# A hybrid decoder step with 32 experts: down projection skewed by one expert, rows scattered in one run on six PSUM banks, and another ending

## What was changed

The order of the matrices becomes gate 0, up 0, gate 1, up 1, down 0, gate 2, up 2, down 1, ..., gate 31, up 31, down 30, down 31: expert e's down product comes behind the up product of expert e+1. The scatter of expert e is one run of 18 products between gate and up of expert e+2; its three blocks go to the banks (6, 7), (3, 4) and (5), so that they don't wait for each other, and the gather behind up waits until VectorE has added them. Transposes of the tokens, of the slots and of the hidden rows stand behind down. The slots' matrices get five buffers in place of three. At the end, down 31 has the scatter of expert 30 in its middle, expert 31's rows are scattered as float32 in six products (no split in three parts), and `final_norm_w` is brought by a DMA broadcast to 128 partitions into a ring place that is free, in place of the 32 products. Everything behind the experts is written inside the branch for one round, ahead of the branch with further rounds. Warm-up products ahead of the experts are cut into narrower ones.

```diff
+    I_GATE, I_UP, I_DOWN = [0] + [3 * j - 1 for j in range(1, E)], [1] + [3 * j for j in range(1, E)], [3 * j + 4 for j in range(E - 1)] + [MATS - 1]
-        return (0, 1, 0, 1, 2)[(j - FIRST) % PER_LOOP]
+        return j % PER_LOOP
-    LAST = [0, 6, 3]
+    SCAT = [(6, 7), (3, 4), (5,)]
+    LAST = [(0, 1), (6, 7), (3,)]
...
-            with eng.If(rounds > 1):
+            with eng.If(rounds < 2):
+                ending()
+                eng.nop()
+            with eng.Else():
                 close_round(0)
...
+            def outputs():
+
+                sp.wait_ge(wUsed, 4 * NEXT + START)
+                sp.dma_start(fnw[0], A["final_norm_w"].partition_broadcast(128)).then_inc(fnwIn, 16)
+                for half in range(2):
+                    w = A["final_norm_w"][HALF * half:HALF * half + HALF]
+                    sp.dma_start(fnw[2][64 * half:64 * half + 64], w.partition_broadcast(64)).then_inc(fnwIn, 16)
...
+                        sigmoid(e)
+                        keep_rows(m, before)
+                        act.wait_ge(wUsed, r * (LPE * E) + it * (LPE * PER_LOOP) + used_after(I_DOWN, j - 1) + START)
+                        act.wait_ge(scatMM, before * 3 + START)
                         act.activation(ysb[0], ps[:, 2, :], ACT.Copy).then_inc(yHigh, 1)
-                        act.wait_ge(yRest, e + 1 + START)
+                        keep_slots(m, before * 3, buf(j + 1))
+                        keep_hidden(e)
+                        act.wait_ge(yRest, before + 1 + START)
                         act.activation(ysb[1], yrest, ACT.Copy).then_inc(yMid, 1)
...
+                def gate_up(e, m, col, j, used, rows=()):
+
+                    prepare(m, col)
+                    dve.wait_ge(wUsed, used + used_after(I_GATE, j) + START)
+                    TS(ga, ps[:, 0, :], LIMIT, None, ALU.min).then_inc(aDone, 1)
+                    dve.wait_ge(aDone, e + 1 + START)
+                    dve.wait_ge(sigDone, e + 1 + START)
+                    TT(gt, ga, gs, ALU.mult).then_inc(tDone, 1)
+                    if rows:
+                        add_rows(*rows)
+                    dve.wait_ge(wUsed, used + used_after(I_UP, j) + START)
+                    dve.wait_ge(hidTMM, e + START)
+                    TS(gu, ps[:, 1, :], LIMIT, -LIMIT, ALU.min, ALU.max).then_inc(uDone, 1)
...
-                    pe.wait_ge(accDone, e * 3 + b + START)
-                    for part in range(3):
-                        for half in range(2):
-                            to = ps[:, 6 + half, :] if b < 2 else ps[64 * half:64 * half + 64, 6, :]
+                    pe.wait_ge(accDone, e * 3 + START)
+                    for b, (t0, n) in enumerate(TOK):
+                        for part in range(3):
+                            for half in range(2):
+                                to = ps[:, SCAT[b][half], :] if b < 2 else ps[64 * half:64 * half + 64, SCAT[b][0], :]
...
+                    product(0, half_c(xgT), I_GATE[j], it, buf(j))
+                    if earlier:
+                        scatter(*earlier)
+                    pe.wait_ge(uDone, e + START)
+                    product(1, half_c(xgT), I_UP[j], it, buf(j))
+                    if earlier:
+                        pe.wait_ge(accDone, (earlier[0] + 1) * 3 + START)
+                    gather(m + 1)
...
+                        gate_up(e, m, j, it, (e2, m, buf(j - 2)) if j > 1 else None)
+                        down(before, j - 1, it)
+                        turn(after)
+                        turn_gates(after)
+                        turn_hidden(e)
...
+                down(e0 + (E - 1), E - 1, 0, [lambda: None, lambda: scatter(e0 + (E - 2), p0 + E, buf(E - 2))])
+                pe.wait_ge(ptLastOut, r + 1)
+                pe.wait_ge(yHigh, e0 + E + START)
+                pe.wait_ge(xgTOut, p0 + (E + 1) + START)
+                for b, (t0, n) in enumerate(TOK):
+                    if b == 1:
+                        pe.wait_ge(accDone, (e0 + (E - 1)) * 3 + START)
+                    for half in range(2):
+                        to = ps[:, LAST[b][half], :] if b < 2 else ps[64 * half:64 * half + 64, LAST[b][0], :]
+                        ins = MM(to, PTLast[64 * half:64 * half + 64, t0:t0 + n], yLast[64 * half:64 * half + 64, :],
+                                 start=True, stop=True)
+                    ins.then_inc(scatMM, 1)
...
-            FN = 52
-            for k in range(D // 128):
-                row = ident[0:FN + 8, FN + k:FN + k + 1]
-                at = 128 * (k % 4)
-                MM(ps[:, 4 + k // 4, at:at + 128], row.broadcast_to([FN + 8, 128]), parRows[:], start=True, stop=True)
-                half = slice(64 * (k // 4), 64 * (k // 4) + 64)
-                ins = MM(ps[half, 2, at:at + 128], row.broadcast_to([FN + 8, 64]), parRows[:], start=True, stop=True)
-            ins.then_inc(fnwMM, 1)
```

More of the change, by code:

```diff
@@ L290, in further_rounds @@
                         eng.nop()
-                eng.nop()
-            with eng.Else():
+                ending()
                 eng.nop()
@@ L379, in _ @@
                     load_matrix(i, e, m)
-                if i % ML == 3 * FIRST - 1 and 3 * FIRST < i < MATS - 1:
-                    sp.sem_inc(endIn, 16)
             sp.wait_ge(roundsDone, 1)
+            NEXT = MATS - NG_ + 2
             def all_loads(r):
-                for i in range(3 * FIRST):
+                for i in range(BEFORE_LOOP):
                     sp.wait_ge(wUsed, r * (LPE * E) + 4 * max(0, i - NG_ + 1) + START)
-                    load_matrix(i, i // 3, i % 3)
+                    load_matrix(i, *matrix_of(i))
@@ L388, in all_loads @@
                 with sp.Fori(0, LOOPS) as it:
-                    for n in range(ML):
-                        i = 3 * FIRST + n
+                    for i in range(BEFORE_LOOP, BEFORE_LOOP + ML):
                         sp.wait_ge(wUsed, r * (LPE * E) + it * (4 * ML) + (4 * (i - NG_ + 1) + START))
-                        load_matrix(i, it * PER_LOOP + i // 3, i % 3)
-                    sp.sem_inc(endIn, 16)
-            further_rounds(sp, all_loads)
+                        j, m = matrix_of(i)
+                        load_matrix(i, it * PER_LOOP + j, m)
@@ L396, in _ @@
+                sp.wait_ge(wUsed, r * (LPE * E) + 4 * (MATS - NG_) + START)
+                load_matrix(MATS - 1, E - 1, 2)
+                sp.sem_inc(endIn, 16)
+                sp.wait_ge(wUsed, r * (LPE * E) + 4 * NEXT + START)
+                sp.sem_inc(aloneS, 1)
             yp = A["y_prompt"][0].rearrange("(b p) d -> b p d", p=128)
             ys = A["y_sample"].rearrange("s t d -> (s t) d")
-            for b in range(2):
-                sp.wait_ge(finDone, b + 1)
-                sp.dma_start(yp[b], yout[:, b, :]).then_inc(yOut, 16)
@@ L401, in _ @@
-            sp.wait_ge(finDone, 3)
-            for half in range(2):
-                sp.dma_start(ys[:, HALF * half:HALF * half + HALF], yout[64 * half:64 * half + 64, 2, 0:HALF]).then_inc(yOut, 16)
+            def outputs():
[4 more added lines that the diff above has]
+                    sp.dma_start(fnw[2][64 * half:64 * half + 64], w.partition_broadcast(64)).then_inc(fnwIn, 16)
+                for b in range(2):
+                    sp.wait_ge(finDone, b + 1)
+                    sp.dma_start(yp[b], yout[:, b, :]).then_inc(yOut, 16)
+                sp.wait_ge(finDone, 3)
+                for half in range(2):
+                    sp.dma_start(ys[:, HALF * half:HALF * half + HALF], yout[64 * half:64 * half + 64, 2, 0:HALF]).then_inc(yOut, 16)
@@ L404, in _ @@
+            further_rounds(sp, all_loads, ending=outputs)
             sp.wait_ge(yOut, 64)
@@ L632, in experts @@
                         act.activation(ysb[0], ps[:, 2, :], ACT.Copy).then_inc(yHigh, 1)
-                        act.wait_ge(yRest, e + 1 + START)
+                        keep_slots(m, before * 3, buf(j + 1))
+                        keep_hidden(e)
+                        act.wait_ge(yRest, before + 1 + START)
                         act.activation(ysb[1], yrest, ACT.Copy).then_inc(yMid, 1)
-                experts(0, range(FIRST))
+                experts(0, range(1, FIRST))
                 with act.Fori(0, LOOPS) as it:
@@ new lines, in norms @@
+            def norms():
+                bring_table(ACT.Sqrt, 3)
+                for b in range(3):
+                    act.wait_ge(accDone, 3 * (E - 1) + b + 1 + START)
+                    if b:
+                        act.wait_ge(finSq, b)
+                    act.activation(junk2[:, 0:WIDE[b]], xb[b], ACT.Square, accum_out=st[:, b:b + 1]).then_inc(finSq, 1)
+                    if b < 2:
+                        act.wait_ge(finSq, b + 1)
+                        total = st[:, b:b + 1]
+                    else:
+                        act.wait_ge(finFoldMM, 1)
+                        total = ps[:, 5, 0:1]
```

(124 more changed lines are left out.)

148 lines of the change are left out of this document (72 added, 76 removed).

## The computation

```python
t = rmsnorm(x, norm_ffn_w).reshape(320, 1024)
vals, idx = top_k(t @ router_w + router_b, 4)
combine = one_hot(idx) weighted by softmax(vals)          # 320 x 32
for e in range(32):                                       # w_gate, w_up, w_down: 1024 x 1024 each
    a = minimum(t @ w_gate[e] + b_gate[e], 7)
    u = clip(t @ w_up[e] + b_up[e], -7, 7)
    hid = (u + 1) * a * sigmoid(1.702 * a)
    y += combine[:, e:e+1] * (hid @ w_down[e] + b_down[e])
x = x + y
out = rmsnorm(x, final_norm_w)
```

## Where the time went without the edit

| what | us |
|---|---|
| time of a launch, median of 3 (lowest to highest) | 1128.46 (1128.17 to 1129.24) |
| the profiled execution: its own time / span of its trace | 1130.27 / 1128.4 |
| TensorE busy | 1103.0 |
| VectorE busy / ScalarE busy | 394.5 / 162.7 |
| all of TensorE's waits for `w_gate` / `w_up` | 10.3 (10 times) / 1.4 (twice) |
| one expert on TensorE with no wait, gate's bias product at 604.18 to the next one at 631.92 | 27.74 |
| in it: one 1024x1024 product with its bias product / gather / one transpose / scatter of three blocks | 7.2 / 2.1 / 0.7 / 2.3 |
| eviction 128x512 on ScalarE (L632) / on VectorE (L991) | 0.60 / 0.69 |
| the loads: mean over the span / in the stretch from 200 to 1000 us | 383 / 427 to 432 GB/s |

### One profiled run, no edit

How to read it: one execution, slowest core, us unless ns; L and a number is a source line. 1 busy time by engine, 2 the same in 40 slices (tenths; PEclk the granted TensorE clock), 3 DMA queues, 4 the chain that set the end, 5 groups by cost and what they waited for, 6 DMA issues and landing times.

```text
span 1128.4 us, 15518 instructions
## 1 busy us (share of the span) xinstructions
PE 1103.0 (98%) x6341; PEld 454.0 (40%) x6341; DVE 394.5 (35%) x703; ACT 162.7 (14%) x284; POOL 18.2 (2%) x45
## 2 busy tenths in 40 slices
PE   8999999999999999999999999999999999999997
PEld 5657754433333333333333333333333333333333
DVE  4165385433333333333333333333333333233233
ACT  3100124211111111111111111111111111111102
POOL 0002000000000000000000000000000000000000
PEclk9999999999999999999999999999999999999997
DMA  9970247999999999999999999999999999999991
GB/s 323 333 227 22 129 159 298 396 428 427 436 428 430 432 432 433 429 432 433 432 430 432 432 432 432 431 432 432 433 431 431 432 433 429 429 429 428 427 423 63
DMA packets 41442, 431.67 MB, mean 383 GB/s; under 512 B 3809, under 2 KB 23069, under 8 KB 26431
## 3 DMA queue, kind: packets, MB, share of 16 engines
q1 hardware_dynamic: 40592, 430.38, 91.3%
q10 hardware_dynamic: 815, 0.82, 0.2%
HBM read 427.48 MB, written 3.71 MB: 382 GB/s over the span
## 4 chain that ended last, share of the span: by engine, by line
PE 79%; DMA 19%; DVE 1%; ACT 0%; issue 0%; SPq 0%; DVEq 0%
PE ps L1428 47%; DMA ring<-in_w_gate 15%; PE ps L1135 9%; PE ps L1402 5%; DMA ring<-in_w_up 4%; PE ps L1254 3%; PE ps L1319 3%; PE ps L1411 2%; PE ps L1322 1%; PE ps L1390 1%; PE ps L1471 1%; PE ps L1125 1%; PE ps L1384 1%; DMA x<-in_x_sample 0%; PE ps L1511 0%; PE ps L1513 0%
## 5 line engine op out<-in xcount | busy, mean ns | idle before, releaser
L1428 PE MATMUL ps<-ring,RT 128*64 128x512 f32 x3072 | 689.8, 594 | 11.7 <-DMA ring<-in_w_gate 10.3
L1428 PEld LDWEIGHTS ps<-ring,RT 128*64 128x64 f32 x3072 | 210.5, 137 | 410.3 <-issue 381.7
L985 DVE SCALAR_TENSOR_TENSOR x<-ps,gates,x 128x1024 f32<-128x1024 f32 (+1 forms) x93 | 102.9, 1106 | 127.6 <-PE ps L1402 126.5
L1135 PE MATMUL ps<-R,ring 128*128 128x320 f32 x384 | 107.5, 436 | 0.3 <-issue 0.3
L991 DVE TENSOR_TENSOR RT<-ps,R 128x512 f32<-128x512 f32 x32 | 22.1, 692 | 228.9 <-ACT R L632 228.9
L1135 PEld LDWEIGHTS ps<-R,ring 128*128 128x128 f32 x384 | 71.8, 190 | 31.2 <-issue 1.8
L1402 PE MATMUL ps<-R 64*128 64x512 bf16 x558 | 76.8, 381 | 0.0
L1025 DVE TENSOR_SCALAR RT<-ps 128x512 f32<-128x512 f32 x32 | 22.1, 692 | 143.1 <-PE ps L1428 143.1
L624 ACT ACTIVATE RT<-RT 128x512 f32<-128x512 f32 x32 | 20.2, 630 | 300.1 <-DVE RT L1019 300.1
L1402 PEld LDWEIGHTS ps<-R 64*128 64x128 bf16 x558 | 20.8, 98 | 86.0 <-issue 50.3
L603 ACT ACTIVATE RT<-ps 128x512 f32<-128x512 f32 x33 | 19.7, 597 | 237.1 <-PE ps L1322 237.1
(11 more groups left out here) (226 smaller groups left out, 559.2 us busy)
## 6 DMA issues: line engine op xcount, KB each, us to landing
ring<-in_w_gate SPq DMA_DIRECT2D x26, 4096.0 KB, 32.5
ring<-in_w_up SPq DMA_DIRECT2D x25, 4096.0 KB, 32.0
ring<-in_w_down SPq DMA_DIRECT2D x25, 4096.0 KB, 32.8
ring<-in_w_up SPq DMA_DIRECT2D x14, 2048.0 KB, 39.0
ring<-in_w_down SPq DMA_DIRECT2D x13, 2048.0 KB, 39.8
ring<-in_w_gate SPq DMA_DIRECT2D x12, 2048.0 KB, 40.8
ring<-in_w_in SPq DMA_DIRECT2D x14, 1024.0 KB, 12.7
ring<-in_w_out SPq DMA_DIRECT2D x4, 1024.0 KB, 10.0
```

Source lines behind the costliest of these rows:

```text
L985: STT(xb[b], rows, gates[:, par, b:b + 1], xb[b], ALU.mult, ALU.add).then_inc(accDone, 1)
L1135: ins = MM(ps[:, n % 2, 0:NT], slot_k(L, 256)[:, k, 128 * half:128 * half + 128], hT[:, k, :], start=(k == 0), stop=(k == KT - 1))
L1428: ins = MM(shape(ps[64 * half:64 * half + 64, bank, :]), lhs(k), cols(w, half), start=False, stop=(k == KT - 1))
```

## On the chip

The kernel needs nearly the same time, 0.34% less.

The changed kernel takes 1125.28 us (median of 7, 1124.57 to 1126.02) against 1128.40 us before: ratio 0.9966, 95% interval 0.9957 to 0.9976. It is 3.1 us faster; 8.3 us had been forecast, and the time lies above the range. The profiled execution of the changed kernel took 1125.92 us, with a span of 1124.1 us; that of before 1130.27 us and 1128.4 us. So the two traces stand 4.3 us apart, 1.2 us more than the medians, because the profiled execution of before was longer than all seven timed ones (1128.17 to 1129.24).

A forecast was written before the change was run, and what follows sets the result against it. Weight loads were taken to bound the expert loop, so its reordering was worth about 0. The last product stays at 1108.2, plus 8.4 gives 1116.6 us, 8.4 us earlier; forecast 1120.2 us, range 1117.5 to 1123.5.

The forecast's parts named there:

- The loop is bound by the loads: Expert loop: weight loads, not TensorE, set the 29.14 us period; skewed order and six banks worth about 0.
- Behind the last arrivals the work is about as long: From the last byte near 1101 us: work differently ordered but about as long, last product kept at 1108.
- The ending is 8.4 us shorter: Last product to last scaling: eviction, scatter, additions and scalings take 8.4 us, ending at 1116.6 us, 8.4 us earlier.
- 3.4 us from the last scaling to the end of the span: Behind the last scaling: the 3.4 us to the span's end in the kernel before, kept unchanged.
- the contrary case: Expert loop: transposes and bank waits expose 2.5 us per expert, TensorE needs 30.2 us, 31 experts lose 34 us: 1154 us.

## Afterwards

### Why the prediction had the right direction and over twice the gain

The main cause of the gain is one piece of the ending: 32 small products that spread the norm weight held the last scalings until 1121.2 us, and the change takes them out. With only these replaced by a DMA broadcast, in the kernel before, it took 1126.06 us (ratio 0.9973, interval 0.9963 to 0.9983), and the stretch from the last eviction to the last scaling fell from 16.68 to 12.56 us. The whole change has the ratio 0.9966 (0.9957 to 0.9976). What all other parts of the change add together can't be told from zero. They are not all idle: in the traces they take another 3.5 us from that stretch (12.56 to 9.10) and give back 0.8 us behind the last load and 1.6 us while the outputs are written. No run has the skewed loop, the six banks or the run of 18 products alone; that these are worth nothing is argued from the loads, below.

The forecast missed because the gain of the ending, nearly right, was booked in full, while two stretches beside it were put down as unchanged and grew.

- **The loop is bound by the loads, so less work of TensorE in it is worth nothing.** Right. The period stayed 29.14 us and the loads at 431 to 432 GB/s, though an expert without waits takes TensorE 0.42 us less. With two thirds of the loop's scatter left out, 1.3 us for each of 31 experts, TensorE's waits for loads rose by about 35 us and the time fell by only 1.5 us; 1.3 us of it is the scatter of expert 30, behind the last wait.
- **Behind the last arrivals the work is about as long; the last product still ends near 1108.** This step failed by 1.7 us in the traces. 0.84 us of it is the change: from the last wait for a load to the eviction it took 15.39 us instead of 14.55. The prediction listed what would stand there (half a down product, three transposes, a whole down product, a scatter) but didn't add it up; at the table's 3.6 + 2.1 + 7.2 + 2.3 us it comes to 15.2 us. Down 31 has a scatter of 2.2 us in it, and its bias product waits 0.46 us for VectorE; the gather of 2.1 us, which stood in this stretch before, now stands ahead of it. It held in three kernels with this order (15.39, 15.40, 15.40), and in the one with a third of the scatter it was 14.10. The other 0.82 us is a later arrival of the last loads. It isn't the change's: in kernels that differ only elsewhere these waits ended anywhere from 1093.43 to 1094.58 us.
- **The ending is 8.4 us shorter from the last product to the last scaling.** The mechanism was right, the term was 0.8 us too large: this stretch fell by 7.6 us, from 16.68 to 9.10. With the 32 products alone replaced it was 12.56 us, 4.1 less. With the whole change but the ending still behind the jump it was 11.44 us, 1.1 less again: the additions were done 5.45 us after the start of the eviction instead of 8.79, with the single float32 scatter in place of three bf16 parts, but VectorE's jump, until then ahead of the additions and partly beside the scatter, now stood bare for 2.25 us ahead of the scalings. With nothing to jump to it was 9.10 us, 2.3 less. Between the start of the eviction and the first addition it took 1.93 us where 1.5 had been allowed: 0.70 us to the first product (0.9 had been allowed) and 1.14 us for the first block's float32 products instead of 0.6. From the first addition to the first reciprocal it took 3.44 us instead of 3.1.
- **3.4 us from the last scaling to the end of the span, as before.** This term was taken over from before, and it failed: it became 5.03 us, 1.6 us given back (4.64 and 4.69 us in the two other kernels with this ending). The engines now leave the branch, over the code of the further rounds, while the outputs are being written. Six instruction loads ran among the output packets, and the outputs took 3.8 and 3.4 us to land instead of 2.7 and 2.4. With the ending written behind the jump again, and nothing else changed, they took 2.7 and 2.4 us, and the stretch 3.4 us; but VectorE then stood still 2.25 us ahead of the scalings. The two nearly cancel: 1125.57 us against 1125.28.
- **In the contrary case 2.5 us per expert are exposed.** Not so: from 240 us to 1095 us TensorE's only marked waits are for loads. The tokens' transpose is waited for once, 0.69 us at the start of the experts, and a delay of 1.5 us at the start of the experts left the time where it was (1124.72 us).

The sum in the traces: -7.58 (ending) + 0.84 (work behind the last load) + 1.62 (outputs) + 0.82 (arrival, which varies) = -4.3 us, 1128.4 to 1124.1. The medians show 3.1 us. The forecast of 1120.2 us missed the median by 5.1 us; in the traces 4.1 us of the miss are 0.82 (ending, too large a gain) + 0.84 + 1.62 + 0.82, and about 1 us is that the traced execution of before stood further above its median (1.9 us) than that of the changed kernel (0.6 us).

The Trainium skill, page "Runtime: NRT & Kernel Launch", section "Instruction fetch mechanics", says that instructions are prefetched in sequence in 16 KiB blocks, and that a taken branch to a place outside the current window makes the engine wait for a DMA fetch of it. The trace agrees: in the kernel with the ending behind the jump VectorE sits idle 2.25 us ahead of its first instruction there, and the two instruction queues move a packet each (16 KB and 8 KB) in that stretch. It doesn't show for which engine. That such fetches cost a stream of outputs beside them 1.0 to 1.1 us per output is this case's own measurement.

### What to carry to other kernels

Where the DMA share is 1.00 over the loop and TensorE waits for a load even briefly at a fixed period, count a change of the loop at zero, and look for the gain between the last wait for a load and the end of the span. Here 40 us less work of TensorE, nearly all of it in the loop, were worth 1.5 us. Cut that tail into stretches (last wait, last eviction, last arithmetic, end of span) and forecast each, the output stretch too: work put behind the last load, even work that "moved", counts in full. Before rebuilding a loop, try the one obstacle that the tail shows alone; here it gave the whole gain, within the intervals.

### What was not expected of the hardware

- A jump over a long piece of code costs in one of two places. Ahead of the ending it is an idle VectorE: 2.25 us, and 2.83 us in the kernel before with the norm weight loaded, where 1.46 us of it weren't covered by the last scatter. Behind it, it is slower outputs: 512 KB took 3.8 us to land instead of 2.7, 128 KB 3.4 instead of 2.4. Why six small loads (0.06 MB) cost that much was not isolated further; the DMA view shows them in the same stretch, and taking them out of it took the delay away.
- The same stream of loads ends up to 1.15 us apart (1093.43 to 1094.58) in kernels whose expert part is the same or nearly so, which is as much as several terms of such a sum. One pair of traces can't settle a difference of that size.
